# Finer interleaving of the gated linear attention's score fills, with the diagonal level moved to the end

## The diff under test

Level 0 moves from the first place of the levels to the last, behind level 1. Each level is no longer issued as a whole: the pair of heads 0 and 1 and the pair 2 and 3 are two jobs, with projection matmuls between them. VectorE copies two heads, does half a top-k round, and copies the other two. The outputs wait for the last head of level 0 in place of level 1; the masks of the top-k come ahead of level 0's copies.

```diff
-        FILLS = ["k0", "k1", "kv0", "kv1", "kv2"] + sum((level(lv) for lv in [0] + LEVELS), []) + OB_FILLS
+        FILLS = ["k0", "k1", "kv0", "kv1", "kv2"] + sum((level(lv) for lv in LEVELS + [0]), []) + OB_FILLS
...
-        FILL_IN = {(7, 0): FILLS[0:5], (7, 1): level(0), (8, 0): level(64), (8, 1): level(32), (9, 0): level(16),
-                   (9, 1): level(8)}
-        LEVEL_AFTER = {(10, 3): 4, (10, 7): 2, (11, 3): 1}
+        FILL_IN = {(7, 0): FILLS[0:5], (8, 0): level(64), (8, 1): level(32), (9, 0): level(16), (9, 1): level(8),
+                   10: level(4) + level(2), 11: level(1) + level(0)}
...
-            for f in FILLS[0:5] + level(0):
+            for f in FILLS[0:5]:
                 empty_fill(f)
...
             for i, lv in enumerate(LEVELS):
-                for h in range(BH):
-                    empty_fill((lv, h))
+                empty_fill((lv, 0))
+                empty_fill((lv, 1))
                 topk_half(late + 2 * i)
+                empty_fill((lv, 2))
+                empty_fill((lv, 3))
                 if i + 2 < len(LEVELS):
                     operand(LEVELS[i + 2])
                 topk_half(late + 2 * i + 1)
             topk_masks()
-            for f in OB_FILLS:
+            for f in FILLS[FILL_NO[(0, 0)]:]:
                 empty_fill(f)
...
-            def whole_level(lv):
-
-                head_pair((lv, 0))
-                head_pair((lv, 2))
-
             def outputs_b(t):
 
                 n = FILL_NO[f"ob{t}0"]
-                pe.wait_ge(fill_emptied, FILL_NO[(1, BH - 1)] + 1)
+                pe.wait_ge(fill_emptied, FILL_NO[(0, BH - 1)] + 1)
                 pe.wait_ge(fill_emptied, n - 2)
...
                 jobs = [(lambda f=f: fill(f)) for f in fs if isinstance(f, str)] + \
-                    [(lambda f=f: whole_level(f[0])) for f in fs if isinstance(f, tuple) and f[1] == 0]
+                    [(lambda f=f: head_pair(f)) for f in fs if isinstance(f, tuple) and f[1] % 2 == 0]
                 return {(3 * KC * (i + 1)) // (len(jobs) + 1): job for i, job in enumerate(jobs)}
...
                         unit_b(s_, i // 2, part=(2 * (i % 2), 2 * (i % 2) + 2))
-                        if (s_, i) in LEVEL_AFTER:
-                            whole_level(LEVEL_AFTER[s_, i])
+                        if s_ in FILL_IN and i % 2:
+                            head_pair(FILL_IN[s_][i - 1])
```

## The program it belongs to

```python
def gla(q, k, v, log_a):               # chunks of 64
    bc = jnp.cumsum(to_chunks(log_a), axis=-2)
    ...
        o_inter = jnp.einsum('bhcd,bhde->bhce', qi * jnp.exp(bi), state)
        decay = jnp.exp(jnp.where(causal[None, None, :, :, None], diff, -jnp.inf))
        att = jnp.einsum('bhid,bhjd,bhijd->bhij', qi, ki, decay)
        o_intra = jnp.einsum('bhij,bhje->bhie', att, vi)
...
        score = jnp.where(s_pos[None, None, :] <= t[None, :, None], score, -jnp.inf)
        _, sel = lax.top_k(score, top_k)
```

## Baseline

| | before |
|---|---|
| time, median of 3 | 527.37 us (527.31 to 527.43) |
| profiled execution | 527.31 us, span 525.6 us |
| TensorE busy | 513.8 us, 98% of the span |
| VectorE busy | 371.1 us, 71% |
| GpSimd busy | 292.3 us, 56% |
| ScalarE busy | 238.8 us, 45% |

### One profiled run, no edit

One profiled execution on the slowest core, in us unless ns is written; L12 is line 12 of the kernel. 1 busy time (PEld: TensorE's weight loads), 2 busy tenths in 40 slices (PEclk: granted clock), 3 DMA queues, 4 the chain that ended last, 5 costly groups with the idle time before them and its releaser, 6 DMA issues.

```text
span 525.6 us, 7516 instructions
## 1 busy us (share of the span) xinstructions
PE 513.8 (98%) x2807; PEld 414.5 (79%) x2807; DVE 371.1 (71%) x770; ACT 238.8 (45%) x374; POOL 292.3 (56%) x180
## 2 busy tenths in 40 slices
PE   7999999999999999999999999999999999999994
PEld 6866888788888888788888889778777677787883
DVE  3795599669957446466451074999989999869824
ACT  6734743233220434734541445456555554167413
POOL 5470755735634175655333317599999997351701
PEclk9999999999999999999999999999999999999998
DMA  8443363222222002200445303502322222402004
GB/s 267 125 140 120 121 199 122 85 76 81 81 80 82 1 1 80 82 0 1 153 169 153 88 0 120 161 25 81 88 85 75 71 64 89 148 0 82 1 0 160
DMA packets 42386, 46.75 MB, mean 89 GB/s; under 512 B 3176, under 2 KB 30851, under 8 KB 42350
## 3 DMA queue, kind: packets, MB, share of 16 engines
q1 hardware_dynamic: 42350, 46.28, 27.8%
HBM read 44.03 MB, written 2.12 MB: 88 GB/s over the span
## 4 chain that ended last, share of the span: by engine, by line
PE 83%; DVE 10%; ACT 3%; issue 1%; DMA 1%; POOL 1%; SPq 0%; POOLq 0%; ACTq 0%; DVEq 0%
PE bank L1508 31%; PE bank L1528 29%; PE bank L1816 3%; PE bank L1726 3%; PE bank L1653 3%; DVE r_va L1071 2%; PE bank L1703 2%; DVE top L1069 2%; PE bank L1804 2%; PE bank L1715 2%; DVE r_ob L1055 1%; PE bank L1822 1%; PE bank L1544 1%; DMA w_raw<-in_w_in_even_dram 1%; PE bank L1592 1%
## 5 line engine op out<-in xcount | busy, mean ns | idle before, releaser
L536 POOL TENSOR_TENSOR w_lo<-w_raw,w_hi 128x2048 fp32r<-128x2048 f32 (+1 forms) x31 | 140.4, 4531 | 101.8 <-ACT w_hi L683 100.8
L1508 PE MATMUL bank<-hT_hi,w_hi 128*128 128x512 f32 (+1 forms) x280 | 112.9, 403 | 0.0
L1508 PE MATMUL bank<-hT_hi,w_lo 128*128 128x512 f32 (+1 forms) x280 | 110.6, 395 | 0.0
L1508 PE MATMUL bank<-hT_lo,w_hi 128*128 128x512 f32 (+1 forms) x280 | 110.5, 395 | 0.0
L1528 PE MATMUL bank<-w_hi,hT_hi 128*128 128x512 f32 x252 | 102.0, 405 | 0.1
L1528 PE MATMUL bank<-w_hi,hT_lo 128*128 128x512 f32 x252 | 98.4, 391 | 0.0
L1528 PE MATMUL bank<-w_lo,hT_hi 128*128 128x512 f32 x252 | 98.3, 390 | 0.0
L683 ACT ACTIVATE w_hi<-w_raw 128x2048 fp32r<-128x2048 f32 (+1 forms) x35 | 65.6, 1878 | 40.1 <-PE bank L1528 35.3
L1325 DVE SCALAR_TENSOR_TENSOR bank<-r_va,pvec,bank 128x512 f32<-128x512 f32 x108 | 76.0, 749 | 0.9
L616 POOL TENSOR_TENSOR r_g<-r_g 128x512 f32<-128x512 f32 x48 | 62.0, 1293 | 11.4 <-ACT r_g L869 5.7
L1508 PEld LDWEIGHTS bank<-hT_lo,w_hi 128*128 128x128 f32 (+1 forms) x280 | 52.3, 187 | 13.9 <-issue 3.4
(11 more groups left out here) (232 smaller groups left out, 787.6 us busy)
## 6 DMA issues: line engine op xcount, KB each, us to landing
w_raw<-in_w_in_even_dram SPq DMA_DIRECT2D x14, 1024.0 KB, 5.2
w_raw<-in_w_in_odd_dram SPq DMA_DIRECT2D x16, 512.0 KB, 4.6
w_raw<-in_w_out_even_dram SPq DMA_DIRECT2D x4, 1024.0 KB, 7.8
w_raw<-in_w_in_odd_dram SPq DMA_DIRECT2D x4, 1024.0 KB, 5.1
w_raw<-in_w_out_odd_dram SPq DMA_DIRECT2D x4, 1024.0 KB, 5.1
r_x<-in_x_dram SPq DMA_DIRECT2D x4, 512.0 KB, 6.0
r_x<-bias_rows SPq DMA_DIRECT2D x4, 512.0 KB, 6.0
r_x<-in_x_dram SPq DMA_DIRECT2D x1, 2048.0 KB, 8.0
```

Source lines behind the costliest of these rows:

```text
L536: nc.gpsimd.tensor_tensor(v(w_lo[j % 3]), v(w_raw[j % 2]), v(w_hi[j % 3]).bitcast(F32), ALU.subtract).then_inc(lo_ready, 1)
L1508: ins = nc.tensor.matmul(proj_bank(g)[0:m, :], w[:, k, P * i:P * i + m], h[:, k, :], start=(n == 0), stop=(n == 3 * KC - 1))
```

## On the chip

Run time went up by 0.89%.

The changed kernel takes 532.03 us (531.91 to 533.58, 4 runs) against 527.40 us (527.31 to 528.67, 4 runs): ratio 1.0089, 95% interval 1.0069 to 1.0108. It is slower, by 4.6 us.

The account below looks back on a forecast made before the run. The prediction took TensorE, busy 98% of the span, to bound the kernel; 1.4 us for added breaks plus 1.6 us for a new wait made 3.0 us, so 530.3 us, range 528.7 to 531.7.

Parts of the forecast that it names:

- The direction: Whole kernel: the change makes it slower, chance 0.80, against 0.14 for within 0.2% and 0.06 for faster.
- the first term: TensorE's order in the fills: cutting levels into half bursts adds about 7 breaks, 1.4 us.
- A break thus costs about 0.09 + 0.11 = 0.20 us: Between projection matmuls and a burst: longer start steps, 0.32 us in and 0.34 out against 0.23, cost 0.20 us.
- The count of 7: Bursts go from 8 to 16, the last running into the outputs, so about 7 more breaks are paid.
- The wait ahead of the outputs: Before the first output: two VectorE copies of level 0 and two hand-overs leave TensorE idle about 1.6 us.
- VectorE would be idle by then: Before level 0's last copies: VectorE is free, its earlier work fitting beside 12 projection matmuls (2.8 us) and a half burst.
- It should reach the end nearly whole: Behind the outputs to the kernel's end: the added 3.0 us should stay nearly whole in the total time.
- The ground that was given: Behind the outputs: TensorE has no wait for the other engines in its list of waits.

## Looking back

### Why the prediction missed

The measured loss is 4.6 us; 3.0 us were forecast, with a range up to 531.7 us, and the time came out at 532.03 us. The forecast was a sum of two terms: 1.4 us for cutting the bursts, 1.6 us for a new wait ahead of the outputs of the gated linear attention (GLA). The direction and both causes held; the first term was mis-sized, 1.4 us for a measured 3.0 us.

- **Main cause: each added burst costs 0.38 us, and there are 8 more.** A burst is a run of fills, the short matmuls that build the scores of GLA, between projection matmuls. The projection uses weights of 128 rows, the fills weights of 64. In a run of projection matmuls the weight loads run ahead of the matmuls; at a burst the first load of 64-row weights starts only with its matmul, and the loads pause for 0.35 us before it. Cutting every level in two made 16 bursts of 8. With the splitting alone (level 0 left first) the kernel took 530.68 us against 527.43 us; TensorE's stretch of fills grew by 3.07 us with no new wait. Cutting the bursts once more added 6.06 us for 16 more. With fills on 128 rows (which sum two heads and give other scores) the loads did not pause, the step into a burst was the ordinary 0.23 us, and two bursts of 16 records took no longer than one of 32. So the price is that of the change of height, with the use of the two row halves that goes with it. The Trainium skill, TensorEngine Tiling (Array Packing), Key Properties, says that changing the tiling mode, not just the tile, drains TensorE; the trace agrees in what it shows of this: at a burst the first load of 64-row weights did not run ahead of its matmul (both start at 163.16 us in the kernel before), and with 128 rows in the fills it did, by 0.23 us.

- **The step that failed: "A break thus costs about 0.09 + 0.11 = 0.20 us", 7 times, 1.4 us.** It measured 3.0 us (3.11 us of added busy time, less 0.11 us in the first outputs, see below). I counted only the lengthened steps at the two ends and took the burst between them as all work. Of its 1.93 us some 0.14 us were a start that is paid once per burst. One trace with bursts of one length can't tell that part from the work by the matmuls' starts; bursts of 8, 16 and 32 records could (0.59, 1.03 and 1.93 us). The weight loads of the kernel before gave a hint, 2.8 us of idle time in 8 pauses. The count of 7 was too low as well: the last burst, which runs into the outputs, pays what lies ahead of it and inside it (0.09 and 0.14 us).

- **The wait ahead of the outputs held.** Estimated at 1.6 us, it was 1.41 us, and the first outputs behind it ran 0.11 us longer (1.98 in place of 1.87 us). Two copies of level 0 took 1.33 us; one was estimated at 0.8 to 0.9 us, while the trace of the kernel before has the copies of that level at 0.73 us. Level 0 put last alone, with whole levels, cost 1.74 us of waiting and 529.16 us; with six projection matmuls between level 0 and the outputs the wait vanished and the changed kernel fell from 532.03 to 530.78 us. That VectorE would be idle by then was right: it waited 2.68 us for the last burst.

- **"It should reach the end nearly whole" held.** The stretch between the first fills and the end of the outputs grew by 4.52 us, the span by 4.5 us. The attention behind it took up nothing: what follows the outputs took 348.9 us before and 349.1 us after. The ground that was given, no wait for another engine behind the outputs, was not quite so: the list of waits has 0.2 us for VectorE there.

- **The finer exchange between TensorE and VectorE had nothing to win.** Before the change, TensorE waited for no other engine between the first fills and the end of the outputs: it was busy for all 73.37 us.

### What to carry to other kernels

On an engine that is always busy, count how often a change makes TensorE go from full-height to half-height weights and back; here each round trip from projection matmuls cost 0.38 us, with 8, 16 or 32 records in the burst, so small half-height jobs belong together. The idle time of the weight loads shows where such a change is, the matmuls' starts alone hide a part of it; the price itself came from bursts of different lengths. Leave work between the last producer and its consumer: six matmuls hid a wait of 1.4 us.

### What was unexpected

Half-height bursts are dear to enter but cheap inside: a record of 64 columns took 0.056 us with the heads on different rows and 0.11 us on all 128. The Trainium skill, TensorEngine Tiling (Array Packing), Theoretical Speedup, gives up to 2 times for a small dimension of at most 64; here it was 2.0 (0.11 / 0.056 us).

The granted clock sagged in some executions, late and far from the change, in 20 us in which TensorE does the small sums of a layer norm among projection matmuls. The row of that stretch in the changed kernel:

```profile
460.99:480.99 20.00, 19.60 (x100) 15.25 (x99) 14.38 (x23) 11.78 (x18) 9.38 (x5) 1.00 0.09 25
```

The same stretch of the run in which each half burst was cut in two once more:

```profile
467.27:487.27 20.00, 19.62 (x93) 15.30 (x92) 12.79 (x21) 10.41 (x16) 9.37 (x5) 0.91 0.08 24
```

A mean of 0.91 is some 3.6 us at 1.2 GHz (0.09 x 20 us x 2) and 16.4 us at 2.4 GHz. TensorE's timeline of that run, behind two bursts of eight one-column sums of about 1 us each:

```profile
478.37 0.99 PE L1827 MATMUL bank<-ones,r_va 128*128 128x1 f32 x8
...
480.10 0.63 PE L1509 MATMUL bank<-hT_lo,w_hi 128*128 128x512 f32 x1
480.52 0.63 PE L1509 MATMUL bank<-hT_hi,w_lo 128*128 128x512 f32 x1
```

Projection matmuls start every 0.42 us there in place of 0.23. What follows the outputs of GLA took 349.1 us in the changed kernel's trace (530.1 less 180.99) and 350.8 us in this one (538.1 less 187.27). The same mean of 0.91 is in the traces with level 0 last and whole levels, with the splitting alone, and with six matmuls between; the kernel before and the changed kernel have 1.00. Why the clock falls in one execution and not in the next, behind the same sums, no run here shows.
